# FFN products in two-by-two blocks by Strassen's identity, attention bias added by VectorE, x and both first norms ahead of the weights, on eight cores

### What is the reference?

```
x = x + 0.5 * swiglu(rms_norm(x, g1), Wg1, Wu1, Wd1)         # x: (2, 8192, 1024), d_ff = 2816
z = rms_norm(x, gm) @ w_in                                    # q 512 | k 128 | v 128 | u 512 | B 512 | C 512
attn = window_attention(q, k, v, sinks, bias)                 # 8 query heads, 2 kv heads, window 128, T5 bias
conv = B * causal_conv_width3(C * u)
x = x + concat(rms_norm(attn, ga), rms_norm(conv, gc)) @ w_out
x = x + 0.5 * swiglu(rms_norm(x, g2), Wg2, Wu2, Wd2)
out = rms_norm(x, gf)
swiglu(h, g, u, d) = (silu(h @ g) * (h @ u)) @ d
```

### Which lines change?

Both halves now have 1,024 own tokens in two tiles of 512; the halo is a third, separate piece of 128 columns in the first half, with its own matmuls. x of each half has a buffer of its own. Weights come in larger entries through six slots, a slot with room for seven blocks of which four come by DMA and three are sums. Gate and up blocks of a pair (two blocks of 128 output features, two halves of K, two tiles of tokens) are computed as seven products in the Winograd form of Strassen's identity: sums of weights and of h are made by VectorE in bf16, partial sums are carried in PSUM, copied by ScalarE from bank to bank, or added by VectorE from SBUF. The down product does the same for output rows 0 to 2 with 4 to 6; rows 3 and 7 stay plain, as are the first two pairs of the first FFN. The bias is added by VectorE to the scores in PSUM, in f32. At the start both x tiles are loaded and normed ahead of the weights' DMAs.

```diff
-ST_LEN = (1152, 1024)
-GROUPS = [list(range(0, 7)), list(range(7, 14)), list(range(14, 22))]
-NS = 13
+NSLOT = 6
+NPAIR = 11
...
+        W = [M.take(es, "w%d_sb" % i, [128, 7, 512], BF16) for i in range(NSLOT)]
...
+        def w_add(n, o, i0, i1, op):
+            w, c = W[n % NSLOT], w_cols(n)
+            S.op("dve", lambda e: e.tensor_tensor(out=w[:, o, 0:c], in0=w[:, i0, 0:c], in1=w[:, i1, 0:c], op=op), ...)
+        def w_sums(n, last=True):
+            later(("w", n), lambda: w_add(n, 4, 2, 3, ALU.add))
+            later(("w", n), lambda: w_add(n, 5, 4, 0, ALU.subtract))
+            later(("w", n), lambda: w_add(n, 6, 1, 5, ALU.subtract))
+            if last:
+                w_s3(n)          # w_add(n, 2, 0, 2, ALU.subtract)
...
+        PROD = {1: (0, ("q", 0)), 2: (1, ("q", 2)), 3: (6, ("q", 3)), 4: (3, ("t", 2)), 5: (4, ("t", 0)), 6: (5, ("t", 1)), 7: (2, ("q", 1))}
...
+            def gprod(n, b, P, start):          # 4 matmuls of 512 columns
+                w = W[n % NSLOT]
+                wi, which = PROD[P]
...
+            def pair(j, ng, nu, split):
+                a0, b0, c0, a1, b1, c1 = 0, 1, 2, 3, 4, 5
...
+                    gprod(ng, 0, 1, True)
+                    put(ps[1], PB(1), ps[0], PB(0))
+                    drain(2)
+                    gprod(nu, 3, 1, True)
+                    put(ps[4], PB(4), ps[3], PB(3))
+                if has_halo:
+                    halo_gu(j, ng, nu)
...
+                gprod(ng, c0, 5, True)
...
+                gprod(ng, b0, 6, False)
+                put(u2b[0][:], u2b[0].k(), ps[b0], PB(b0))
...
+                gprod(ng, b0, 7, False)
+                put(u3b[0][:], u3b[0].k(), ps[b0], PB(b0))
...
+                dve_add(u3b[0], c0, u3b[0])
+                dve_add(u3b[1], c1, u3b[1])
...
+                gprod(ng, b0, 4, False)
+                s = next_sl()
+                silu(s, ps[b0], PB(b0))
+                amul(j, 3, u3b[1][:], u3b[1].k(), u3b[0])
+                gprod(nu, b1, 4, False)
+                amul(j, 2, ps[b1], PB(b1), s)
+                gprod(ng, c0, 3, False)
+                dve_add(u2b[0], c0, u2b[0])
...
+            def dprod(dp, P, start, then=None):     # 11 matmuls of 512 columns, from three entries
...
-                            e.matmul(ps[b], lhsT=identb[:], rhs=BH[:, jc, kv * 512:(kv + 1) * 512], start=False, stop=False)
-                            inst = e.matmul(ps[b], lhsT=identb[:], rhs=BL[:, jc, kv * 512:(kv + 1) * 512], start=False, stop=True)
...
+                    S.op("dve", lambda e, jc=jc, ba=ba: e.tensor_tensor(out=psall[:, ba:ba + 2, :], in0=psall[:, ba:ba + 2, :],
+                                                                        in1=B[:, jc, :].rearrange("p (a b) -> p a b", a=2), op=ALU.add), ...)
...
+        for t in range(2):
+            for i in range(4):
+                toks.append(load(x0[:, t, 2 * i:2 * i + 2, :] ..., xsem[4 * t + i], ..., "act" if t == 0 and i % 2 == 1 else "sp"))
...
+        gates[0] = [toks[5]]
+        w_issue()
...
+        for t in range(2):
+            r = norm_full(x0, t, 6 + t, 2)
+            for kc in range(8):
+                h_mul(x0, kc, t, G_FFN1, r)
```

More of the change, by code:

```diff
@@ L84, in op @@
         E = self.engs[eng]
-        need = []
-        for k in reads:
+        rk, wk = set(), set()
+        for v in reads:
+            rk.update(v)
+        for v in writes:
+            wk.update(v)
+        need = list(extra)
+        for k in rk | wk:
             r = self.R(k)
@@ L89, in op @@
                 need.append(r.w)
[L90 to L95, removed]
+        for k in wk:
+            need.extend(self.R(k).r.values())
         if dma is not None:
@@ L141, in emit, with __init__, k, __getitem__ @@
         block.sync(runner("sp"))
[L143 to L147, removed]
+BLK = 256
+class Ten:
+    def __init__(self, h, addr, shape, isz):
+        self.h, self.addr, self.shape, self.isz = h, addr, shape, isz
+        self.memo = {}
+    def k(self, *idx):
+        key = tuple((i.start, i.stop) if isinstance(i, slice) else i for i in idx)
+        got = self.memo.get(key)
+        if got is None:
+            off = np.zeros((1,), np.int64)
+            dims = list(self.shape[1:])
+            full = list(idx) + [slice(None)] * (len(dims) - len(idx))
+            for d, i in zip(dims, full):
+                if isinstance(i, slice):
+                    ar = np.arange(i.start or 0, d if i.stop is None else i.stop)
+                else:
+                    ar = np.array([i])
+                off = (off[:, None] * d + ar[None, :]).reshape(-1)
+            lo = self.addr + off * self.isz
+            got = self.memo[key] = frozenset(np.unique(lo // BLK).tolist()) | frozenset(np.unique((lo + self.isz - 1) // BLK).tolist())
+        return got
+    def __getitem__(self, idx):
+        return self.h[idx]
@@ new lines, with __init__, take, align @@
+class Mem:
+    def __init__(self, nc):
+        self.nc = nc
+        self.at = 16512
+        self.top = 16512
+    def take(self, es, name, shape, dt):
+        isz = 4 if dt == F32 else 2
+        n = isz
+        for s in shape[1:]:
+            n *= s
+        h = es.enter_context(self.nc.sbuf_tensor(name, shape, dt))
+        t = Ten(h, self.at, shape, isz)
+        self.at += (n + 31) // 32 * 32
+        self.top = max(self.top, self.at)
+        return t
+    def align(self, es, name):
+        pad = -self.at % BLK
+        if pad:
+            self.take(es, name, [128, pad // 4], F32)
@@ new lines, in build_program @@
+        M.align(es, "pad1")
+        vprev = M.take(es, "vprev_sb", [128, 2, 128], BF16)
+        cuprev = M.take(es, "cuprev_sb", [128, 4, 32], BF16)
+        halo = M.take(es, "halo_sb", [128, 64], F32)
+        epst = M.take(es, "eps_sb", [128, 64], F32)
+        sm = [M.take(es, "sm%d_sb" % i, [128, 64], F32) for i in range(2)]
+        rden = []
+        for i in range(2):
+            rden.append(M.take(es, "rden%d_sb" % i, [128, 8, 1], F32))
+            M.align(es, "padr%d" % i)
+        W = [M.take(es, "w%d_sb" % i, [128, 7, 512], BF16) for i in range(NSLOT)]
@@ new lines, in build_program, with overlay, mk_h @@
+        hh = M.take(es, "hh_sb", [128, 8, 128], BF16)
+        def overlay(*makers):
+            at0, top = M.at, M.at
+            for mk in makers:
+                M.at = at0
+                with ExitStack() as sub:
+                    mk(sub)
+                top = max(top, M.at)
+            M.at = at0
+            size = top - at0
+            es.enter_context(nc.sbuf_tensor("ov%d" % at0, [128, size // 4], F32))
+            M.at = top
+        ns = {}
+        def mk_h(e):
+            ns["hq"] = M.take(e, "hq_sb", [128, 4, 4, 512], BF16)
+            ns["ht"] = M.take(e, "ht_sb", [128, 3, 4, 512], BF16)
+            ns["u2"] = [M.take(e, "u2_%d_sb" % i, [128, 512], F32) for i in range(2)]
+            ns["u3"] = [M.take(e, "u3_%d_sb" % i, [128, 512], F32) for i in range(2)]
+            ns["sl"] = [M.take(e, "sl%d_sb" % i, [128, 512], F32) for i in range(2)]
@@ new lines, in build_program, with mk_x, f, mk_xmix @@
+        overlay(mk_a, mk_a_lead, mk_a_mix)
+        rs = [M.take(es, "rs%d_sb" % i, [128, 512], F32) for i in range(3)]
+        X = [None, None]
+        MX = [None, None]
+        def mk_x(i):
+            def f(e):
+                X[i] = M.take(e, "x%d_sb" % i, [128, 2, 8, 512], F32)
+            return f
+        def mk_xmix(i):
+            def f(e):
+                m = MX[i] = {}
+                m["mix"] = M.take(e, "mix%d_sb" % i, [128, 8, 1024], BF16)
+                m["conv"] = M.take(e, "conv%d_sb" % i, [128, 4, 1024], F32)
+            return f
@@ L204, in build_program @@
-        last_out = {}
[L205 to L216, removed]
@@ new lines, in build_program @@
+        wsem = [S.dma_sem("rg%d" % i) for i in range(NSLOT)]
+        xsem = [S.dma_sem("xl%d" % i) for i in range(10)]
+        osem = [S.dma_sem("os%d" % i) for i in range(8)]
+        bsem = [S.dma_sem("bs%d" % i) for i in range(2)]
+        su = {n: S.dma_sem("su_" + n) for n in ("gains", "gattn", "sinks", "halo", "ident", "xh")}
+        last_out = {}
+        entries = stage_entries() * 2
+        NE = len(entries)
+        st_ = dict(issued=0, released=0, consumed=0, sl=0, rs=0, sq=0)
+        gates = {}
@@ new lines, in w_sums, with w_s3, later, drain @@
+        def w_sums(n, last=True):
+            assert n < st_["issued"]
+            later(("w", n), lambda: w_add(n, 4, 2, 3, ALU.add))
[3 more added lines that the diff above has]
+                w_s3(n)
+        def w_s3(n):
+            later(("w3", n), lambda: w_add(n, 2, 0, 2, ALU.subtract))
+        bg = []
+        def later(tag, fn):
+            bg.append((tag, fn))
+        def drain(k=1):
+            for _ in range(k):
+                if bg:
+                    bg.pop(0)[1]()
@@ new lines, in flush, with drain_low, need, q_of @@
+        def flush():
+            while bg:
+                bg.pop(0)[1]()
```

(246 more changed lines are left out.)

1446 lines of the change are left out of this document (744 added, 702 removed).

### What does the profiler show before the change?

One profiled execution on the slowest core, in us unless ns is written; L12 is line 12 of the kernel. 1 busy time (PEld: TensorE's weight loads), 2 busy tenths in 40 slices (PEclk: granted clock), 3 DMA queues, 4 the chain that ended last, 5 costly groups with the idle time before them and its releaser, 6 DMA issues.

```text
span 1295.2 us, 18401 instructions; the slowest of 8 cores (1281.1 to 1295.2 us)
## 1 busy us (share of the span) xinstructions
PE 1229.3 (95%) x6474; PEld 612.4 (47%) x6564; DVE 462.7 (36%) x791; ACT 320.8 (25%) x539; POOL 169.5 (13%) x324
## 2 busy tenths in 40 slices
PE   3899999999998999999999799999999999999996
PEld 1566656656554444444444344444444444444442
DVE  2623232253345523141273222313424552314125
ACT  3310101143444310101441001013344431010122
POOL 2011102102000121102111011110200012110200
PEclk9999999999998999999999989999999999999998
DMA  8653527417321873728429755362623146272713
GB/s 238 114 90 54 86 33 106 66 17 106 50 34 25 195 100 45 109 33 122 66 36 191 213 88 78 51 103 40 99 42 48 25 67 99 42 112 33 122 25 130
DMA packets 59352, 107.98 MB, mean 83 GB/s; under 512 B 5888, under 2 KB 11136, under 8 KB 59136
## 3 DMA queue, kind: packets, MB, share of 16 engines
q0 software_dynamic: 45504, 82.86, 42.5%
q1 hardware_dynamic: 12080, 20.71, 5.2%
q10 hardware_dynamic: 1680, 3.24, 0.8%
HBM read 181.24 MB, written 8.39 MB: 146 GB/s over the span
## 4 chain that ended last, share of the span: by engine, by line
PE 85%; DMA 8%; DVE 3%; ACT 2%; issue 2%; POOL 0%; SPq 0%; DVEq 0%; ACTq 0%; POOLq 0%
PE psall L485 43%; PE psall L546 23%; PE psall L574 8%; DMA outT<-xT_sb 4%; PE psall L840 4%; DMA ring_sb<-ws 2%; DMA xT_sb<-xT 2%; PE psall L349 2%; PE psall L490 1%; PE psall L734 1%; PE psall L733 1%; PE psall L663 1%; DVE xT_sb L415 1%; PE psall L610 1%; PE psall L729 1%
## 5 line engine op out<-in xcount | busy, mean ns | idle before, releaser
L485 PE MATMUL psall<-hT_sb,ring_sb 128*128 128x512 bf16 (+1 forms) x3055 | 616.1, 362 | 6.9 <-DMA ring_sb<-ws 4.0
L485 PEld LDWEIGHTS psall<-hT_sb,ring_sb 128*128 128x128 bf16 x3096 | 302.8, 98 | 317.2 <-issue 8.1
L546 PE MATMUL psall<-aT_sb,ring_sb 128*128 128x512 bf16 (+1 forms) x1561 | 320.3, 365 | 9.9 <-DVE xT_sb L553 8.6
L253 POOL DMA_DIRECT2D ring_sb<-ws x316 | 167.0, 538 | 1069.7 <-PE psall L485 413.0
L502 DVE TENSOR_TENSOR aT_sb<-psall,sS_sb 128x512 bf16<-128x512 f32 (+1 forms) x198 | 128.1, 647 | 463.4 <-PE psall L485 448.5
L500 ACT ACTIVATE sS_sb<-psall 128x512 f32<-128x512 f32 (+1 forms) x198 | 111.1, 561 | 704.9 <-PE psall L485 663.9
L546 PEld LDWEIGHTS psall<-aT_sb,ring_sb 128*128 128x128 bf16 x1584 | 155.6, 98 | 171.8 <-issue 16.3
L553 DVE SCALAR_TENSOR_TENSOR xT_sb<-psall,xT_sb 128x512 f32<-128x512 f32 (+1 forms) x216 | 139.7, 647 | 175.4 <-PE psall L546 162.0
L574 PE MATMUL psall<-hT_sb,ring_sb 128*128 128x384 bf16 (+3 forms) x675 | 126.4, 341 | 1.8 <-DVE rden_sb L759 0.8
L574 PEld LDWEIGHTS psall<-hT_sb,ring_sb 128*128 128x128 bf16 x680 | 66.4, 99 | 56.0 <-issue 6.1
L363 DVE SCALAR_TENSOR_TENSOR hT_sb<-xT_sb,gains_sb,psall 128x384 bf16<-128x384 f32 (+1 forms) x96 | 59.7, 675 | 33.0 <-ACT psall L354 30.1
(11 more groups left out here) (76 smaller groups left out, 375.9 us busy)
## 6 DMA issues: line engine op xcount, KB each, us to landing
ring_sb<-ws POOLq DMA_DIRECT2D x316, 256.0 KB, 5.4
outT<-xT_sb SPq DMA_DIRECT2D x6, 1024.0 KB, 17.2
xT_sb<-xT SPq DMA_DIRECT2D x2, 2048.0 KB, 18.5
xT_sb<-xT SPq DMA_DIRECT2D x2, 1536.0 KB, 31.1
convT_sb<-xT SPq DMA_DIRECT2D x1, 2048.0 KB, 12.7
outT<-xT_sb SPq DMA_DIRECT2D x4, 512.0 KB, 3.0
EB_sb<-biasT ACTq DMA_DIRECT2D x1, 1024.0 KB, 17.3
EB_sb<-xT SPq DMA_DIRECT2D x1, 1024.0 KB, 15.8
```

Of the source, the lines that this page charges most:

```text
L253: S.op("pool", lambda e, slot=slot, ci=ci: e.dma_start(out=ring[:, slot, :], in_=ws_d[ci]), writes=[("ring", slot)], dma=ringsem[slot], ex ...
L485: inst = e.matmul(ps[b][:, 0:n], lhsT=ring[:, s, kc * 128:(kc + 1) * 128], rhs=hT[:, kc, t0:t0 + n], start=(kc == 0), stop=(kc == 7))
L546: inst = e.matmul(ps[b][:, 0:n], lhsT=ring[:, s, o * 128:(o + 1) * 128], rhs=aT[:, fl, t0:t0 + n], start=(fl == 0), stop=(fl == len(dslots ...
```

### What were the times without the change?

| | |
|---|---|
| time, median of 3 runs (lowest to highest) | 1298.01 us (1296.63 to 1298.3) |
| span of the profiled execution, slowest core | 1295.2 us |
| span of all cores in it | 1281.1 to 1295.2 us |
| mean granted TensorE clock, core by core | 0.990 to 0.998 |
| TensorE matmuls busy | 1229.3 us, 95% |
| VectorE busy | 462.7 us, 36% |
| ScalarE busy | 320.8 us, 25% |
| GpSimd busy (issues of weight DMAs) | 169.5 us, 13% |
| share of TensorE in the chain that ended last | 85% |

### What was expected?

TensorE was taken to bound the kernel wherever the change acts. From 1298 us, 102 of FFN matmuls, 15 of bias and 8 of exchange came off; 4 for the halo, 25, 10, 3 and 3 went on: 1218, forecast 1216 (1182 to 1262).

### What happened to the run time?

Run time went down by 2.4%.

The changed kernel takes 1266.2 us, the kernel before 1296.63 us in the same rounds (1298.01 us ahead of them): a ratio of 0.9764, 95% interval 0.9748 to 0.978. It is faster by 2.4%, with 1216 us forecast and a range of 1182 to 1262: the time lies 4 us above the range, and the gain is 30 us where 82 were forecast. The profiled execution of the changed kernel has a span of 1264.2 us, 31.0 us under that of before.

What follows compares the result with a forecast made beforehand.

Steps and rivals of the forecast that it cites:

- I keep 15 us: Mixer: 128 bias matmuls go, 27 us; 32 VectorE adds of about 1.2 us enter the path to Exp; net gain 15 us.
- The saving in matmuls: FFN gate, up and down: seven products for eight remove 468 matmuls at 0.219 us over four stages, 102 us.
- waits in the FFNs: FFN pairs: VectorE's block sums fit beside the matmuls, but chains through three PSUM banks wait now and then, 25 us in all.
- the start: Kernel start, TensorE idle for 24 of 40 us before: both x tiles and norms ahead of the weights add 10 us.
- the exchange of x between the halves: Between the two token halves: x in a buffer of its own returns 8 us.
- the tail: End of the kernel: a longer tail costs 3 us.
- small work: Halo: small work on it costs 3 us.
- the sum of 1218 us: Whole kernel: 1298 - 102 + 4 - 15 + 25 + 10 - 8 + 3 + 3 = 1218 us.
- the slower case that the forecast named: FFNs: bf16 sums at 0.69 us fill VectorE, pairs and down stages wait, ending near 1305 us; slower had chance 0.05.

### Why was the prediction wrong?

**The main cause.** The change moved the attention bias from TensorE to VectorE, and this made the two loops of attention and convolution longer instead of shorter. They grew by 47.5 us (159.9 to 207.4), of which only some 3 belong to the mixer's other edits. Put alone into the kernel before, that move cost 50 us (1294.84 to 1345.39); taken out of the changed kernel, it gave back 38 (1266.2 to 1227.79). The rest of the change alone is thus worth 5.2% (ratio 0.948), not 2.4%.

**The step that failed** is "I keep 15 us": removing 128 bias matmuls was credited with 27 us of TensorE time, less 12 for the adds, which enter the path from scores to Exp, "where banks are few". The path and the prices were right: an add was put at about 1.2 us and took 1.224. The waits on that path were mis-sized: in place of 12 us, TensorE stood idle for 51 us more in the loops than with the bias on TensorE, and needed 21 us more for the rest of its matmuls there at a lower clock. What was not asked is where the adds stand in VectorE's queue. They came behind the last operation of the step before, a scaling that itself waits for three ScalarE operations; in the step looked at, ready scores lay for 3.6 us. Add and Exp in a row then held up the PSUM banks that convolution matmuls take next. When those matmuls were given other banks, the ScalarE copies that empty these stood behind Exp instead, and the time stayed the same (1265.28 us). With nothing but that one scaling moved behind the next step's adds, the kernel took 1231.95 us. The Trainium skill, in "PSUM — Partial Sum Buffer", section "Engine vs sequencer instructions", says that the queues of ScalarE, VectorE and GpSimd are strictly first in, first out; the trace agrees, with adds that start at 955.03 us, behind the scaling, on scores that were done by 951.41.

**The clock made the waits dearer**, and the forecast had no term for it. In the loops the mean granted clock was 0.81 and 0.86 after the change, 0.96 and 1.00 before; behind a wait of 4.34 us, matmuls of 512 columns lay 0.43 us apart, the lower of TensorE's two levels (1.2 GHz of 2.4), and 0.22 us apart ahead of it. The kernel with the scaling moved issues the same matmuls, at a mean clock of 0.92 and 0.96, and TensorE is busy for 129.4 us in the loops where it was busy for 143.5: 14 us came back with the clock. The Trainium skill, in "TensorE: Matmul & The Clock Gate", section "A second HAM failure mode: psum-queue depth-cycling", tells of a kernel whose cycling through PSUM banks lets TensorE idle between groups so that its clock swings between the two levels; the rows here show such a swing, with waits that go back to the order of VectorE's queue.

**The saving in matmuls was right, and idle time outside the loops was over-estimated.** The forecast took 102 us off TensorE for 468 fewer FFN matmuls at 219 ns and put 4 back for the halo: 98 us. Outside the loops TensorE's busy time fell by some 97 us (1080.1 to 983.5). For waits in the FFNs, the start, the exchange of x between the halves, the tail and small work 33 us of idle time were added; it grew by some 18 (55.2 to 73.3). So the stretches outside the loops gained 78.5 us where 65 were forecast, and this hid part of the miss: with the loops 62.5 us above the forecast (+47.5 for -15) and the rest 13.5 below it, the sum of 1218 us becomes 1267; 1266.2 were measured. The halo's matmuls took 65 and 60 ns each against 62 assumed.

**The start was mis-sized.** x and both norms ahead of the weights were charged 10 us; the first gate matmul starts at 25.6 us, before it was 26.8, and TensorE is idle for 23.8 of the first 80 us where it was 25.0. The separate x buffer of each half was credited with 8 us, of which 1 shows as idle time: around the exchange TensorE was idle for 9.0 us before (663 to 746 us) and for 7.9 after (660 to 707). The tail was put at 3 us and grew by 2. These three, -1, -1 and +2, nearly cancel, so that almost all of the 18 us by which idle time outside the loops grew stands against the 28 put down for FFN waits and small work.

**The VectorE load was nearly right.** A bf16 sum of 512 was taken at 0.37 us and measured at 0.421; the slower case that the forecast named, 0.69 us a sum and VectorE as the limit, did not happen: VectorE is busy for 69 of 104 us in an FFN. The Trainium skill, "VectorE: DVE Perf Modes", section "The perf-mode tier table (the rule you actually need)", gives `tensor_tensor` a twofold rate for bf16 in SBUF and a single rate for fp32; the traces agree, with 1.22 us for a bf16 sum of 2,048 against 2.28 us for a difference of 2,048 written in f32 in the kernel before.

**Not settled:** how much of the middle stretch's 43 us each edit is worth was not isolated; only their sum is measured. With the scaling moved, 27.6 us of waits for Exp remain in the loops; whether other banks or a further change of order would remove them was not tried.

### What carries over to other kernels?

When work moves from a full engine to one that is half idle, price its place in that engine's order, and not its duration alone: ask what stands ahead of it, what that waits for, and which buffers or copies stand behind it. An operation at the end of a dependent chain (here a scaling that waits for three operations of another engine) is best put behind the next step's urgent work, which here gave back 34 us; even so the kernel stayed 4 us slower than with the bias on TensorE (1231.95 against 1227.79). Waits of some 4 us in most steps also went with a mean granted clock of 0.81 and 0.86, so read the granted clock stretch by stretch and not for the span: the span's mean fell only from 0.99 to 0.97.

### What did the runs show that was not expected?

Giving the blocked matmuls other PSUM banks moved 53.3 us of waits for Exp to 61.8 us of waits for copies and left the time where it was: two different links behind the same adds and Exp carried the same delay, so the wait that a profile names first need not be the one to remove. And the granted clock followed the waits: 0.81 and 0.86 in the loops where a step waited some 4 us (0.80 and 0.86 with the other banks), 0.92 and 0.96 where, with the scaling moved, a step waited 2, and 0.98 and 1.00 with the bias on TensorE.
